# One trunk kernel: the even layer's projections, convolutions, norms and modulations arranged anew

**Profiler page.** One profiled execution on the slowest core, in us unless ns is written; L12 is line 12 of the kernel. 1 busy time (PEld: TensorE's weight loads), 2 busy tenths in 40 slices (PEclk: granted clock), 3 DMA queues, 4 the chain that ended last, 5 costly groups with the idle time before them and its releaser, 6 DMA issues. The chain is left out here.

```text
span 4808.2 us, 58481 instructions
## 1 busy us (share of the span) xinstructions
PE 4269.4 (89%) x21725; PEld 3560.1 (74%) x21725; DVE 3301.8 (69%) x5014; ACT 1782.4 (37%) x3350; POOL 1484.4 (31%) x844
## 2 busy tenths in 40 slices
PE   3987888669999999989999957889999997999997
PEld 1951588568788888768888846878888876888885
DVE  2369566432887887668888843257977965888887
ACT  1230100122367777522222232223777764222222
POOL 1000011010011213367777710000211233777774
PEclk8988999789999999999999978999999998999998
DMA  3225200114458788998888701355778799888884
GB/s 130 66 98 189 99 5 1 35 56 156 156 193 259 236 237 281 295 314 291 290 290 289 264 20 35 105 170 173 225 233 253 236 313 299 289 291 292 289 292 169
DMA packets 566618, 951.07 MB, mean 198 GB/s; under 512 B 295264, under 2 KB 317024, under 8 KB 560992
## 3 DMA queue, kind: packets, MB, share of 16 engines
q1 hardware_dynamic: 188000, 534.59, 33.0%
q0 software_dynamic: 73728, 268.47, 16.0%
q10 hardware_dynamic: 304640, 144.73, 10.6%
HBM read 794.56 MB, written 153.09 MB: 197 GB/s over the span
## 5 line engine op out<-in xcount | busy, mean ns | idle before, releaser
L735 POOL DMA_INDIRECT p1uring<-in_urows,p1eidx x128 | 171.6, 1340 | 850.6 <-DVE p1ew L850 608.3
L735 POOL DMA_INDIRECT p0uring<-in_urows,p0eidx x128 | 168.8, 1318 | 848.8 <-DVE p0ew L850 606.8
L602 PE MATMUL p1ups<-hi,p1uwhi 128*128 128x512 f32 x1024 | 416.5, 407 | 13.4 <-DVE p1uwlo L745 13.4
L602 PE MATMUL p0ups<-hi,p0uwhi 128*128 128x512 f32 x1024 | 418.0, 408 | 11.3 <-DVE p0uwlo L745 11.3
L964 PE MATMUL p1vps<-p1vwhi,p1vvhi 128*128 128x512 f32 x1024 | 399.7, 390 | 23.6 <-DVE p1vwlo L928 23.6
L964 PE MATMUL p0vps<-p0vwhi,p0vvhi 128*128 128x512 f32 x1024 | 399.2, 390 | 23.0 <-DVE p0vwlo L928 23.0
L910 POOL TENSOR_TENSOR p0vvlo<-p0vraw,p0vvhi 128x1024 fp32r<-128x1024 f32 x128 | 361.0, 2821 | 170.6 <-ACT p0vvhi L896 170.6
L910 POOL TENSOR_TENSOR p1vvlo<-p1vraw,p1vvhi 128x1024 fp32r<-128x1024 f32 x128 | 356.1, 2782 | 174.9 <-ACT p1vvhi L896 174.9
L602 PE MATMUL p0ups<-hi,p0uwlo 128*128 128x512 f32 x1024 | 403.7, 394 | 0.0
L602 PE MATMUL p0ups<-lo,p0uwhi 128*128 128x512 f32 x1024 | 403.5, 394 | 0.0
L602 PE MATMUL p1ups<-hi,p1uwlo 128*128 128x512 f32 x1024 | 402.0, 393 | 0.0
(11 more groups left out here) (479 smaller groups left out, 10753.4 us busy)
## 6 DMA issues: line engine op xcount, KB each, us to landing
p0uraw<-in_u SPq DMA_DIRECT2D x128, 512.0 KB, 4.0
p0vraw<-in_vrows SPq DMA_DIRECT2D x128, 512.0 KB, 4.2
p1uraw<-in_u SPq DMA_DIRECT2D x128, 512.0 KB, 4.1
p1vraw<-in_vrows SPq DMA_DIRECT2D x128, 512.0 KB, 4.3
slab<-in_ada_w SPq DMA_DIRECT2D x24, 2048.0 KB, 8.5
a_scratch<-p0ua_out ACTq DMA_DIRECT2D x128, 256.0 KB, 3.9
g_scratch<-p0ug ACTq DMA_DIRECT2D x32, 1024.0 KB, 9.6
p0vga<-g_scratch SPq DMA_DIRECT2D x128, 256.0 KB, 4.3
```

The lines of the kernel that those rows point to most:

```text
L602: mm = nc.tensor.matmul(psums[b % 2][:], x[:, b % 3, c * P:(c + 1) * P], y[:, c, S_CTX:T], start=c == 0 and n == 0, stop=c == NC - 1 and n ...
L735: nc.gpsimd.indirect_dma_start(out=ring[:, n % RING, :], out_offset=None, in_=table, in_offset=bass.IndirectOffsetOnAxis(ap=eidx[:, n:n + ...
```

**Old kernel.**

| | us |
|---|---|
| median of 3 runs | 4813.02 |
| profiled execution, its own time | 4810.0 |
| its span | 4808.2 |
| TensorE busy | 4269.4 (89%) |
| VectorE busy | 3301.8 (69%) |
| ScalarE busy | 1782.4 (37%) |

**Task.**

```
mod = silu(cond) @ ada_w[l] + ada_b[l]          # 1024 -> 6*1024, for two conditions; sh1,sc1,g1,sh2,sc2,g2
h   = rmsnorm(x, g) * (1 + sc1) + sh1
p   = h @ w_in_ab                               # q,k,v | z | alpha,beta | conformer a, gate
qkv = silu(depthwise_conv(qkv, 7 taps)); q,k = l2norm per head; beta = sigmoid; log_g = -exp(a_log)*softplus(...)
o_a = gated delta rule, forward and backward, 4 heads; then rmsnorm per head * norm_g * silu(z)
u   = a * sigmoid(gate); hh = depthwise_conv(u, 31 taps) + b; o_b = silu(layernorm(hh))   # 512 channels
x   = x + g1 * (concat(o_a, o_b) @ w_out_ab)
x   = x + g2 * peer(rmsnorm(x) * (1 + sc2) + sh2)    # product-key experts, not touched
```

**Patch.** Four parts.

- `mixer_in_stage` takes the place of "wqkv", "wzc", `decay_stage` and `qkv_norm_stage`. It is one Block, written out without loops, of 25 jobs in the order conformer (8), alpha and beta (1), q, k, v (12), z (4). VectorE's short convolution of a pair of blocks runs two jobs behind, `TAP_SLOTS` places 44 of the 124 conformer tap instructions, ScalarE applies Sigmoid and Silu while it copies out.
- The norms of q, k, of the delta output and the layernorm are compact: the matmul has the squares as its stationary operand and 4 columns of ones as its moving one, so that sums come out as one number for each token and head; root and reciprocal run on 128x40 elements; a ScalarE copy widens them and matmuls with the identity (`spread`, 5 for 640 tokens) turn them back into the wide form in PSUM.
- The other 80 tap instructions stand in `delta_stage`, two in each level and two at the end of each unit. `mixer_out_stage` takes the place of `conformer_stage`'s layernorm and `gated_norm_stage`.
- The 20 slabs that stood in stages 5 and 6 go to the norm stages (4 in n10, 4 in n20, 6 in n11, 2 in n21) and to `mixer_out_stage` (4). Each user has its own window tensor.

```diff
@@ norm_stage @@
                         nc.scalar.copy(out[0][:, c, :], h[:, c % 2, :]).then_inc(hi_ready, 1)
+                if mod:
+                    mod.take_rows(act)
...
                 sum_of_squares(nc, pe, m["ones"], sq, sq_ready, sq_used, (ssA, ssB), NC)
+                if mod:
+                    mod.products(pe)
+                    mod.turn(pe)
...
+                if mod:
+                    mod.finish(dve)
@@ mixer_in_stage @@
+TAP_SLOTS = {4: 2, 5: 3, 6: 2, 7: 3, 8: 2, 9: 3, 10: 3, 23: 2, 24: 2}
...
+            def spread(b):
+                pe.wait_ge(widened, b + 1)
+                if b:
+                    pe.wait_ge(normed, 2 * b)
+                for t in range(TILES):
+                    mm = nc.tensor.matmul(bc[:, t, :], wide[:, b % 2, t, :], ident, start=True, stop=True)
+                mm.then_inc(bc_done, 1)
+
+            for s in range(JOBS):
...
+                for k in range(2):
+                    if k and s >= Z_JOB:
+                        spread(2 * (s - Z_JOB) + 1)
...                         # 24 matmuls of a half
+                    if s == QKV_JOB + 4 + 2 * i:
+                        pe.wait_ge(squared, 2 * (i + 1))
+                        for b in (2 * i, 2 * i + 1):
+                            for t in range(TILES):
+                                mm = nc.tensor.matmul(ss[:, t, b, :], sq[:, b % 2, col_a(t * P):col_a(t * P) + P], m["ones"][:, 0:4],
+                                                      start=True, stop=True)
+                if Z_JOB - 1 <= s < JOBS - 1:
+                    spread(2 * (s - Z_JOB + 1))
... @block.scalar
+            for s in range(JOBS + 1):
+                if s:
+                    evacuate(s - 1)
+                if s + 2 < JOBS and s + 2 != AB_JOB:
+                    split_hi(weight_of(s + 2))
...
+                    if s == QKV_JOB + 4 + 2 * i:
+                        finish_pair(i)              # Silu of two blocks, squares of two q or k blocks
+                if s == Z_JOB - 1:
+                    act.wait_ge(var_ready, 2)
+                    nc.scalar.activation(std[:], var[:], ACT.Sqrt).then_inc(std_ready, 1)
+                    act.wait_ge(inv_ready, 1)
+                    widen(0)
+                    widen(1)
... @block.vector
+            for s in range(JOBS):
+                if s + 2 < JOBS and s + 2 != AB_JOB:
+                    split_lo(weight_of(s + 2))
...
+                i, odd = divmod(s - QKV_JOB - 2, 2)
+                if 0 <= i < 3 * HEADS // 2:
+                    convolve(i, range(HALF_TAPS, TAPS_A) if odd else range(HALF_TAPS))
+                if s == Z_JOB - 1:
+                    dve.wait_ge(ss_done, HEADS)
...                         # var, wait for the root, reciprocal
+                if s >= Z_JOB:
+                    scale(2 * (s - Z_JOB))
+                    scale(2 * (s - Z_JOB) + 1)
+                for _ in range(2 * TAP_SLOTS.get(s, 0)):
+                    dve.wait_ge(gated, 4 if taps.at < 2 * TAPS_B else 8)
+                    taps.step(dve)
@@ delta_stage @@
                         v.tensor_tensor(Qt[:, hs, :], gbc[:, hs, :], mask, ALU.mult).then_inc(qt_done, 1)
+                    tap(1)
                     for dr in range(2):
...                         # X, Z
+                        if dr == 0:
+                            tap(1)
                 if n + 1 < TILES:
                     widen(units[n + 1][0])
+                tap(2)
@@ mixer_out_stage, TensorE @@
+            for t in range(TILES):
+                for b in range(NB):
+                    mm = nc.tensor.matmul(csums[:, 0, t, :], acc[:, b, tile_col(t):tile_col(t) + P], ones, start=b == 0, stop=b == NB - 1)
...                         # 20 matmuls for the delta output's squares
+            pe.wait_ge(cwide_done, 1)
+            spread(bcs, cwide[:, 0]).then_inc(cbc_done, 1)
+            mod.products(pe, range(0, 1))
+            for h in range(HEADS):
+                pe.wait_ge(owide_done, h + 1)
+                if h:
+                    pe.wait_ge(scaled, h)
+                spread(bo, owide[:, h % 2]).then_inc(obc_done, 1)
...                         # at h == 1: 20 matmuls for the layernorm's variance
+            pe.wait_ge(rwide_done, 1)
+            spread(bcs, cwide[:, 1]).then_inc(rbc_done, 1)
+            mod.products(pe, range(1, 4))
+            mod.turn(pe)
@@ build @@
+        beside = {(0, 0): (d, 0, 4, 4), (0, 1): (d, 1, 0, 4), (1, 0): (d, 1, 4, 6), (1, 1): (d, 1, 10, 2)}
```

More of the change, by code:

```diff
@@ L231, in _ @@
         def _(dve):
-            nc.vector.memset(m["window"][:], 0.0).then_inc(cleared, 1)
+            dve.wait_ge(cond_ready, 1)
+            mod.place(dve)
             mod.finish(dve)
@@ L243, in sum_of_squares, with norm_stage @@
         mm.then_inc(sq_used, 1)
-def norm_stage(nc, m, tag, mul, add, out):
+def norm_stage(nc, m, tag, mul, add, out, beside=None):
     sm = Sems(nc, tag)
@@ L298, in norm_stage, with _ @@
             else:
+                if mod:
+                    @block.sync
+                    def _(sp):
+                        mod.load(sp)
                 @block.gpsimd
@@ new lines, with __init__, step, finish @@
+CF_JOBS = 2 * (B_CH // P)
+AB_JOB = CF_JOBS
+QKV_JOB = AB_JOB + 1
+Z_JOB = QKV_JOB + 3 * HEADS
+JOBS = Z_JOB + HEADS
+N_A = LEN_A - TAPS_A + 1
+N_B = LEN_B - TAPS_B + 1
+TAP_SLOTS = {4: 2, 5: 3, 6: 2, 7: 3, 8: 2, 9: 3, 10: 3, 23: 2, 24: 2}
+class ConformerTaps:
+    def __init__(self, nc, sems, hh, acc, w, first=0):
+        self.nc, self.sems, self.hh, self.acc, self.w, self.at, self.n = nc, sems, hh, acc, w, first, [0, 0]
+    def step(self, dve):
+        pair, rest = divmod(self.at, 2 * TAPS_B)
+        tap, e = divmod(rest, 2)
+        b, sem, v = 2 * pair + e, self.sems[pair], self.nc.vector
+        x, wt, out = self.hh[:, b, tap:tap + N_B], self.w[:, b, tap:tap + 1], self.acc[:, b, :]
+        if self.n[pair] >= 2:
+            dve.wait_ge(sem, self.n[pair] - 1)
+        if tap == 0:
+            v.tensor_scalar(out, x, wt, self.w[:, b, TAPS_B:TAPS_B + 1], ALU.mult, ALU.add).then_inc(sem, 1)
+        else:
+            v.scalar_tensor_tensor(out=out, in0=x, scalar=wt, in1=out, op0=ALU.mult, op1=ALU.add).then_inc(sem, 1)
+        self.at += 1
+        self.n[pair] += 1
+    def finish(self, dve):
+        for sem, n in zip(self.sems, self.n):
+            if n:
+                dve.wait_ge(sem, n)
@@ L1028, in _ @@
-                pe.wait_ge(rows_taken, 1)
-                for t in range(TILES):
-                    mm = nc.tensor.transpose(abps[:, t, :], rows[0:K, t * P:(t + 1) * P], m["mats"][0:K, IDENT, 0:K])
-                mm.then_inc(made, 1)
-                pe.wait_ge(steps, 5)
-                for dr in range(2):
-                    for t in range(TILES):
-                        mm = nc.tensor.matmul(gps[:, t, dr * 4:dr * 4 + 4], m["mats"][:, INCL + dr, :], lg[:, t, dr * 4:dr * 4 + 4],
-                                              start=True, stop=True)
@@ L1037, in _ @@
-                mm.then_inc(summed, 1)
-            @block.scalar
-            def _(act):
-                st = Steps(act, act_steps)
-                act.wait_ge(full, 32)
-                nc.scalar.copy(wabhi[:], wab[:]).then_inc(wsplit, 1)
-                act.wait_ge(rows_made, 1)
-                nc.scalar.copy(halves(rows[0:K, :]), abT[0:K, :, 0:HALF]).then_inc(rows_taken, 1)
-                act.wait_ge(steps, 1)
-                st.link(nc.scalar.activation(abuf[:, 0], alpha[:], ACT.Abs))
-                st.link(nc.scalar.activation(abuf[:, 0], abuf[:, 0], ACT.Exp, scale=-1.0))
-                st.done(nc.scalar.activation(abuf[:, 1], abuf[:, 0], ACT.Ln, bias=1.0))
-                st.done(nc.scalar.activation(abuf[:, 2, 0, :], alog[:, 0, :], ACT.Exp))
-                st.done(nc.scalar.activation(beta[:], abps[:, :, 8:16], ACT.Sigmoid))
-                st.wait()
@@ new lines, in _ @@
+                mm.then_inc(mm_done, 1)
+                if s == AB_JOB + 1:
+                    pe.wait_ge(evac_done, AB_JOB + 1)
+                    for t in range(TILES):
+                        mm = nc.tensor.transpose(abps[:, t, 0:K], rows[0:K, t * P:(t + 1) * P], m["mats"][0:K, IDENT, 0:K])
+                    mm.then_inc(turned, 1)
+                if s == AB_JOB + 6:
+                    pe.wait_ge(steps, 5)
+                    for dr in range(2):
+                        for t in range(TILES):
+                            mm = nc.tensor.matmul(abps[:, t, K + dr * 4:K + dr * 4 + 4], m["mats"][:, INCL + dr, :],
+                                                  lg[:, t, dr * 4:dr * 4 + 4], start=True, stop=True)
+                    mm.then_inc(summed, 1)
@@ L1370, in delta_stage @@
     masked_in, causal = sm("masked_in"), sm("causal")
+    taps = ConformerTaps(nc, [sm(f"conf{j}") for j in range(2)], hh, acc, cw, taps_before)
     DH = 2 * HEADS
@@ L1515, in widen, with tap @@
```

(15 more changed lines are left out.)

712 lines of the change are left out of this document (363 added, 349 removed).

**After the run.** New time over old: 0.9707, so faster.

The changed kernel takes 4670.23 us (median of 4 runs, 4666.74 to 4675.43) where the kernel before, on the same chip, took 4812.72 (4811.23 to 4813.5): a ratio of 0.9707, 95% interval 0.9695 to 0.9720. The forecast was 4656, with a range of 4631 to 4700. The profiled execution took 4669.94 us against 4810.0, and the stages of the two traces account for all of the difference. A stage is measured here from its first instruction or transfer to that of the next, and rows are rounded. The second row holds the joint stage, or what it replaces, together with the short tokens stage behind it; the joint stage alone went from 428.4 to 225.0 us, the tokens stage from 8.9 to 8.0.

The account below looks back on a forecast made before the run. Bounds: TensorE in "wzc", VectorE in the next two stages, hand-overs in decay and gated norm. -207 + 12 + 14.5 + 23 = -157.5 us on 4810.0: 4652.5, as median 4656; own range 4640 to 4675, 8 in 10 4631 to 4700.

Parts of the forecast that it names:

- The joint stage: Merged projections, convolutions, norms and decays: 222 us with the barrier against 428.6, TensorE jobs 7.03 us apart; -207 us.
- Its losses at the end: Jobs 20 to 22 of the joint stage: TensorE waits 3.9, 5.8 and 4.1 us for VectorE, together 13.8 us.
- The delta stage: Taps in its gaps: 2.2 us a unit, 11 for five, plus 1 for GpSimd's lock; +12 us.
- The count by the rule of the Trainium skill: Delta stage: two taps a unit may each wait up to one GpSimd instruction, 1.04 us; up to 10 us, giving +21.
- The output stage: Replaces 42 us of gated norm and the layernorm; ends at 56.5 us, last third waiting for a slab; +14.5 us.
- The bounds of +5 and +35: Output stage: +5 us if the slabs are covered, +35 at the lower clock.
- Rival (a): Stop and go: small matmuls and hand-overs lower the clock in the output stage and joint stage's end; 34 us, 4690; 14%.
- (b): Delta stage: every tap delays an X in full, 65 us instead of 12; 4709; 5%.
- (d): Sums, spreads and waits hold TensorE at 1.2 GHz for the whole joint stage: 175 and 21 us more; 4852; 3%.
- Rival (c): Better case: taps fit, slabs land earlier, the joint stage's end loses 4 us instead of 14; 4631; 6%.
- The norm stages: Slabs there: +2.5 in n10, +2.5 in n20, +17.5 in n11, +0.7 in n21; sum +23 us, bounds +5 and +45.

Follow-up runs that it names:

- experiment 8: Changed kernel with 42 of the joint stage's 44 conformer taps left out, so the convolution is incomplete: 4666.9 us, ratio 0.9698 to the kernel before.
- experiment 1: Changed kernel with VectorE's scaling of a q, k pair put ahead of the convolution step in joint-stage jobs 21 and 22: 4653.75 us, ratio to before 0.9668.
- experiment 6: Changed kernel with 78 of the delta stage's 80 conformer taps left out, so the convolution is incomplete: 4654.16 us, ratio 0.9671 to the kernel before.
- experiment 7: Changed kernel with ten delta-stage taps moved to the joint stage, a level's second gap left free and six taps at each unit's end: 4660.25 us.
- experiment 5: Changed kernel with the output stage's 60 small sum matmuls moving 128 columns of ones instead of 4: 4654.79 us, ratio 0.9671 to the kernel before.
- experiment 11: The kernel of experiment 10, with the output stage's second slab in threes ahead of the second, third and fourth head spread: 4624.68 us.
- experiment 9: Changed kernel with the second layer's twelve slabs moved from the three later norm stages into the output stage: 4759.45 us, ratio to before 0.9899.
- experiment 10: Changed kernel with four edits: scaling ahead of convolution, joint-stage small sums spread out, delta taps moved, 128 columns in the output stage's sums: 4633.86 us.

**Why the prediction was right, and where it was not.**

**The joint stage** (-207 predicted; -204.3 measured, of which the tokens stage is 0.9) was right in its main reading: blocks at TensorE's 7.03 us, VectorE under it (experiment 8). Its losses at the end were sized 3.9, 5.8 and 4.1 us. The last two measured 5.1 and 4.0 and are for the scaling behind the convolution, as worked out (experiment 1); the first did not come as a wait at all. In its place the low clock took about 1.5 us (8.5 instead of 7.03) in each of three jobs, and 4.4 behind the two waits, which the sum had left out. The sum came out near because these 9 us stand against 4.7 us of waits that it had too many: 225.0 us where it said 222. That is luck in part.

**The delta stage** (+12, measured +14.3): the level came out at 6.33 where the step said 6.35, and the second gap is what makes it late (experiments 6, 7). The count by the rule of the Trainium skill ("SBUF — State Buffer", "SBUF: two separate sides"), with each early tap waiting out a GpSimd instruction, gave +21 and did not come: the measured part of the taps is 12.8. The count of two taps in each unit was right, but they waited 0.6 us each on average and not a whole 1.04. The forecast allowed 1 us for the lock; the ten taps took 6.0 us more on VectorE, and how much of this lies on the stage's path is not shown.

**The output stage** (+14.5, measured +29.1) is the step that failed. It priced "20 + 20 sums (8.8 us), spread (1.1)" at full clock; they took 17.3 and 2.48. The 20 sums between the head spreads took 5.39 where 4.4 were meant, and the spreads behind them 2.48 to 2.50. It also placed the bound at the last slab's load, where 0.93 us was waited. The bounds of +5 and +35 held it, and the row for it was there: the earlier trace rows has such a group at 4.43 us for ten. I read that as the price of a stage that waits much, because the same trace had it after a wait of 7.45 us, and took the halved number for a TensorE that is kept busy. Experiment 5 shows that the clock of a busy TensorE fell with 4 columns and not with 128.

**Rival (a)** named the right cause, small matmuls and hand-overs that pull the clock down, and was given 14%. Less of it came than its price of 34 us: the output stage took 14.6 us over the forecast where it had 22, and the clock behind the joint stage's two waits cost 4.4 where it had 12; the 4.6 us behind the groups in the joint stage it did not have. The hand-overs are a part of it at the ends of both stages (experiments 1 and 11), the small matmuls the larger one in the output stage (experiment 5). The rule of the Trainium skill ("TensorE: Matmul & The Clock Gate", Part 1), that the half rate is the default and activity lifts it, agrees with the rows behind the waits (0.65 and 0.73, and 1.00 where experiment 1 takes the waits away). The 19 us at 0.50 came with TensorE busy for 18.92 of them. **Rivals (b) and (d)** fell: the taps cost 12.8 and not 65 us, and the joint stage ran at 0.93 of full clock, with jobs of 7.03 us wherever it was 1.00. **Rival (c)** asked for a cheaper end of the joint stage; it took an edit to get it.

**The norm stages** (+23, measured +16.3): six slabs in n11 cost 14.7, of which 14.5 are the slabs (experiment 9). Four cost nothing: n10 even became 0.6 shorter, where I had given four slabs 2.5.

**Open.** The first layer's experts took 7.2 us more, with unchanged code. In the traces of all kernels made from the changed one these stages are longer than before (1752.0 to 1756.7 us, against 1748.3 in the one trace of the kernel before), so it is not chance of one run of the changed code; what causes it was not tried. The second layer's experts vary as much, from 1747.2 to 1753.9 us, and lie on both sides of the 1750.9 of before. The sum over the stages was off by 17.5 us: the output stage by 14.6, these experts by 7.2, the joint stage by 2.7 and the delta stage by 2.3, less the 6.7 of over-priced norm stages and 2.6 of small stages. So errors of both signs keep the total inside the range of 4640 to 4675. Of the medians it is 14, since the profiled execution of before lay 3 under its median.

**What to carry to other kernels.**

A merge of stages is worth what the sum of their times exceeds the one engine that then bounds them, and was forecast here to a few us from that engine's block time; what it leaves is at the seams, where one engine's instruction order makes the other wait. Look at the clock of a stretch that is busy, not only at its idle time: a group of tiny matmuls ran at half rate here, or left part of the next job at it. Widening their moving operand to 128 columns cost next to nothing and helped in both stages; spreading them among large ones helped in the joint stage and did nothing in the output stage. A gap holds an instruction only if the whole of it fits; the slabs and taps that did were free, those that were a little too long cost their overhang each time.

**What the runs showed of the hardware that was not expected.**

- Float32 matmuls with 128 rows and 4 moving columns, back to back, kept the granted clock at 0.50 for 19 us with TensorE busy 18.92 of them; the same number with 128 columns reached 1.00 within the first group, or (experiments 10 and 11) never left it. In experiment 6 the clock of the narrow ones fell from 1.00 to 0.50 within the first group, with TensorE never idle. Both take 0.23 us each at full clock, so the narrow form saves next to nothing.
- Ten of them (2.29 us) between jobs that run at 1.00 put the next job partly at the lower level, 0.80 over 8.4 us, behind two or three of five such groups in each execution. One of them behind every three products did nothing in three executions.
- Three small ones to one 512-column float32 matmul, behind such a group, stayed at 0.50 for 15 us, the large ones included (1.87 us for a pair of records instead of 1.02).
- Taking 7.7 us of waits out of the joint stage gave some 12 us: the clock that had fallen behind them had cost 4.4.
